# Own projection units spread in quarters over the RWKV tiles, and new orders for four engines

**Trace summary.** The page is one execution under the profiler, slowest core; times in us unless marked ns, Lnnn a source line. Parts: engine busy times, 40 slices in busy tenths (PEclk is TensorE's granted clock), DMA queues, the critical chain, the costliest instruction groups (busy, mean ns, idle before and its releaser), DMA issues. The chain is left out here.

```text
span 442.5 us, 14881 instructions; the slowest of 8 cores (437.8 to 442.5 us)
## 1 busy us (share of the span) xinstructions
PE 415.8 (94%) x6426; PEld 355.9 (80%) x6426; DVE 325.9 (74%) x501; ACT 244.3 (55%) x410; POOL 163.5 (37%) x182
## 2 busy tenths in 40 slices
PE   5999999999998999999999999999998999999993
PEld 5688888888997888878888888888887788888882
DVE  0991955554489668877869687786679899999993
ACT  3961000000046356767766667758535888787871
POOL 2845887322266635556455354630310000000000
PEclk9699999999999999999999999999999999999997
DMA  7978202111131000312121121213316999999901
GB/s 195 320 255 283 90 0 96 49 47 49 47 100 44 3 3 5 81 40 82 46 59 53 50 58 51 80 47 116 98 49 228 269 311 349 340 324 315 362 24 47
DMA packets 17841, 56.04 MB, mean 127 GB/s; under 512 B 3952, under 2 KB 3952, under 8 KB 17776
## 3 DMA queue, kind: packets, MB, share of 16 engines
q1 hardware_dynamic: 17776, 55.09, 39.3%
HBM read 54.56 MB, written 0.52 MB: 124 GB/s over the span
## 5 line engine op out<-in xcount | busy, mean ns | idle before, releaser
L1243 DVE TENSOR_TENSOR w_lo<-w_raw,w_hi 128x1024 fp32r<-128x1024 f32 x72 | 86.2, 1232 | 4.2 <-ACT w_hi L655 1.3
L655 ACT ACTIVATE w_hi<-w_raw 128x1024 fp32r<-128x1024 f32 x72 | 75.1, 1060 | 14.3 <-PE bank L1950 8.8
L655 ACT ACTIVATE wu_hi<-w_raw 128x1024 fp32r<-128x1024 f32 x20 | 20.8, 1053 | 78.7 <-PE bank L1579 58.9
L956 POOL TENSOR_TENSOR wu_lo<-w_raw,wu_hi 128x512 fp32r<-128x512 f32 (+1 forms) x20 | 43.1, 2159 | 56.8 <-ACT wu_hi L655 56.6
L655 ACT ACTIVATE GX<-bank 128x512 f32<-128x512 f32 (+1 forms) x80 | 39.8, 549 | 14.0 <-PE bank L1632 13.8
L1019 POOL TENSOR_TENSOR ss<-ss,neg_half 128x1 f32<-128x1 f32 (+1 forms) x3 | 2.8, 926 | 110.1 <-DVE ss L1534 92.1
L1243 DVE TENSOR_TENSOR ET<-bank,level 128x256 f32<-128x256 f32 x80 | 29.9, 414 | 13.8 <-PE bank L1632 13.6
L1632 PE MATMUL bank<-ET,GX 64*64 64x64 f32 x1280 | 31.8, 222 | 3.7 <-ACT GX L655 2.0
L1197 DVE TENSOR_TENSOR z_tmp<-bank,rs1b 128x512 f32<-128x512 f32 x17 | 11.0, 687 | 31.5 <-PE bank L1579 31.4
L1632 PEld LDWEIGHTS bank<-ET,GX 64*64 64x64 f32 x1280 | 27.5, 134 | 8.1 <-ACT GX L655 7.1
L1632 PE MATMUL bank<-GX,ET 64*64 64x128 f32 (+1 forms) x1024 | 32.0, 259 | 1.1 <-DVE ET L1243 0.8
(11 more groups left out here) (252 smaller groups left out, 1053.2 us busy)
## 6 DMA issues: line engine op xcount, KB each, us to landing
w_raw<-in_w_rest SPq DMA_DIRECT2D x56, 512.0 KB, 9.3
w_raw<-in_w_units SPq DMA_DIRECT2D x20, 512.0 KB, 10.0
w_raw<-in_w_rest SPq DMA_DIRECT2D x128, 64.0 KB, 2.3
xs<-in_x_t SPq DMA_DIRECT2D x8, 512.0 KB, 11.4
x<-in_x_own SPq DMA_DIRECT2D x1, 512.0 KB, 3.6
gf_s<-in_g_final SPq DMA_DIRECT2D x1, 512.0 KB, 7.5
out<-y_out SPq DMA_DIRECT2D x2, 256.0 KB, 2.2
w2a_s<-in_w2a SPq DMA_DIRECT2D x1, 256.0 KB, 15.6
```

The source lines that it names most:

```text
L655: return nc.scalar.activation(o, i, f, **kw)
L956: G.tensor_tensor(flat(wu_lo[n % UNIT_RING][:])[:, c], w_raw[n % RAW][:, c], flat(wu_hi[n % UNIT_RING][:])[:, c].bitcast(F32), ALU.subtrac ...
L1243: return V.tensor_tensor(o, a, b, op)
```

**Timings so far.**

| what | value |
|---|---|
| median time of three runs | 444.75 us |
| the profiled execution's time | 444.35 us |
| its span, first to last instruction | 442.5 us |
| TensorE busy over the span | 415.8 us (94%) |
| VectorE, ScalarE, GpSimd busy | 325.9, 244.3, 163.5 us |
| TensorE idle from 22 to 130 us | 0 us |
| TensorE idle from 130 to 290 us | 11.9 us (busy 148.15 of 160) |
| TensorE idle from 290 us to the end | 9.9 us (busy 143.06 of 153) |
| last own-unit matmul starts | 157.7 us |

**Reference program.**

```python
h = rms_norm(x, attn_norm_g[l])
z = h @ w_in[l]                      # q, k, v of the attention, and zr
zs = zr + (zr_prev - zr) * rwkv_mu[l]
attn_out = sliding_window_attention(q, ka, va, attn_sinks[l])
# RWKV-7, one step per token, per head:
sa = S @ a_t
S = S * w_t + sa b_t + v_t k_t
y_t = S @ r_t
x = x + jnp.concatenate([attn_out, rwkv_out], axis=-1) @ w_out[l]
x = x + jnp.square(jax.nn.relu(h @ w_up[l])) @ w_down[l]
return rms_norm(x, final_norm_g)
```

**Modification.** Units 9 to 11 stay in the head. Units 12 to 19 are cut into quarters of six matmuls and put at 32 places of the TensorE list inside tiles 0 to 5, each named by the step that it follows; their splits and evictions are placed in the same way in the other lists. Units 5 to 8 (now v for all tokens) are cut into quarters of twelve matmuls and mixed with the first steps of tile 0, which begins as soon as k and the low-rank inputs are there. The transposes of v go to PSUM bank 1. All four lists are in a new order. Buffers are laid out anew: own units take two weight buffers in turn, and the raw weight slots for the later stages are filled at other points.

```diff
-RK0, RV0, RWA = 0, 4, 8
+RK0, RWA, RV0 = 0, 4, 5
-RAW = 9
+RAW = 5
+SPARE = 4
+FIRST = 5
+IN_HEAD = 12
+def unit_buffer(n):
+    return n % UNIT_RING if n < N_ALL else (n - N_ALL) % 2
 PE_HEAD = [
-    ("proj", 9), ("proj", 10), ("lora", 0), ("proj", 11), ("ssq", 0), ("proj", 12), ("proj", 13), ("tr_v", 0),
-    ("proj", 14), ("rx", 0), ("proj", 15), ("proj", 16), ("proj", 17), ("proj", 18), ("lb", 0), ("ln", 0),
-    ("lora", 1), ("proj", 19), ("a0", 0), ("b0", 0), ("ssq", 1), ("lakv", 0), ("a1", 0), ("b1", 0),
...
+    ("q0", 5), ("q1", 5), ("lora", 0), ("q2", 5), ("ssq", 0), ("q3", 5), ("q0", 6), ("q1", 6), ("q2", 6),
+    ("q3", 6), ("q0", 7), ("q1", 7), ("q2", 7), ("rx", 0), ("q3", 7), ("q0", 8), ("q1", 8), ("q2", 8),
+    ("q3", 8), ("proj", 9), ("proj", 10), ("tr_v", 0), ("proj", 11), ("lb", 0), ("ln", 0), ("lora", 1),
...
+PE_FILL = [
+    (("a4", 0), ("p0", 12)), (("a5", 0), ("p1", 12)), (("a5", 0), ("p2", 12)), (("u0", 0), ("p3", 12)),
+    (("a4", 1), ("p0", 13)), (("tr_v", 2), ("p1", 13)), (("lb", 2), ("p2", 13)), (("ln", 2), ("p3", 13)),
...
+    (("as1", 4), ("p0", 18)), (("as1", 4), ("p1", 18)), (("as1", 4), ("p2", 18)), (("a1", 5), ("p3", 18)),
+    (("a4", 5), ("p0", 19)), (("a4", 5), ("p1", 19)), (("tr_v", 6), ("p2", 19)), (("u0", 5), ("p3", 19)),
+]
+DVE_FILL = [
+    (("E0", 1), ("ev", 12)), (("xw0", 1), ("lh", 12)), (("G0", 2), ("ev", 13)), (("ET4", 0), ("lh", 13)),
...
+ACT_FILL = [
+    (("ksq", 1), ("hi", 12)), (("ksq", 1), ("hi", 13)), (("tw", 3), ("hi", 14)), (("pe", 3), ("hi", 15)),
...
+POOL_FILL = [
+    (("kx", 1), ("lo", 12)), (("aa2", 1), ("lo", 13)), (("kx", 3), ("lo", 14)), (("kka", 4), ("lo", 15)),
...
+def in_order(head, tile_steps, tiles, tail, fill):
+    out = []
+    for at in head + [(step, i + t) for i in range(tiles) for step, t in tile_steps] + tail:
+        out += [at] + [step for anchor, step in fill if anchor == at]
+    return out
-    "tr_v": [("tr_v", 7)], "vt": [("vt", 7)], "tr_0": [("tr_0", 7)], "tr_1": [("tr_1", 7)], "bonus": [("bonus", 7)],
+    "tr_v": [("tr_v", 1)], "vt": [("vt", 7)], "tr_0": [("tr_0", 7)], "tr_1": [("tr_1", 7)], "bonus": [("bonus", 7)],
+MAKES["p0"] = [("own", 7)]
-SLOTS = [2, 3, 4, 5, 6, 7, 8, 9, 10, 11, 0, 1, 12, 13, 14, 15]
+SLOTS = [5, 6, 7, 8, 0, 1, 2, 3, 4, 9, 10, 11, 12, 13, 14, 15]
+                elif s >= RAW + SPARE:
+                    sp.wait_ge(dve_read, units_done(N_IN, 2))
                 elif s >= RAW:
-                    sp.wait_ge(proj_full, units_done(N_ALL if s < RAW + 3 else N_IN, 2))
+                    sp.wait_ge(z_ok, N_ALL)
+            def own_quarter(i):
+                def products(n):
+                    u_ = unit_buffer(n)
+                    if i == 0:
+                        pe.wait_ge(wu_hi_ok, n + 1)
+                        wait_low(pe, n)
+                        wait_bank(pe, "own", n)
+                    for k in range(i * KT // 4, (i + 1) * KT // 4):
+                        for s, (w, a) in enumerate(((wu_hi, h_hi), (wu_hi, h_lo), (wu_lo, h_hi))):
+                            o = M(bank("own")[:, 0:2 * P], w[u_][:, k, :], a[:, TILES // 2 - 1, k, :],
+                                  start=k == 0 and s == 0, stop=k == KT - 1 and s == 2, skip_group_check=True)
+                    if i == 3:
+                        o.then_inc(filled("own"), 1)
+                return products
+            def full_quarter(i):
+                def products(n):
+                    u_ = unit_buffer(n)
+                    if i == 0:
+                        pe.wait_ge(wu_hi_ok, n + 1)
+                        wait_low(pe, n)
+                        pe.wait_ge(dve_read, units_done(n - 1, 2))
+                    for k in range(i * KT // 4, (i + 1) * KT // 4):
+                        for s, (w, a) in enumerate(((wu_hi, h_hi), (wu_hi, h_lo), (wu_lo, h_hi))):
+                            last = k == KT - 1 and s == 2
+                            for h in range(2):
+                                o = M(unit_bank(n, h)[:], w[u_][:, k, :], a[:, 2 * h:2 * h + 2, k, :],
+                                      start=k == 0 and s == 0, stop=last, skip_group_check=True)
...
```

More of the change, by code:

```diff
@@ L70, with buffer_before @@
 AHEAD = 2
+IN_HEAD = 12
+def unit_buffer(n):
+    return n % UNIT_RING if n < N_ALL else (n - N_ALL) % 2
+def buffer_before(n):
+    return n - UNIT_RING if n < N_ALL + 2 else n - 2
 WARM = 15
@@ L78 @@
 PE_HEAD = [
-    ("proj", 9), ("proj", 10), ("lora", 0), ("proj", 11), ("ssq", 0), ("proj", 12), ("proj", 13), ("tr_v", 0),
-    ("proj", 14), ("rx", 0), ("proj", 15), ("proj", 16), ("proj", 17), ("proj", 18), ("lb", 0), ("ln", 0),
-    ("lora", 1), ("proj", 19), ("a0", 0), ("b0", 0), ("ssq", 1), ("lakv", 0), ("a1", 0), ("b1", 0),
-    ("tr_0", 0), ("a2", 0), ("b2", 0), ("rx", 1),
+    ("q0", 5), ("q1", 5), ("lora", 0), ("q2", 5), ("ssq", 0), ("q3", 5), ("q0", 6), ("q1", 6), ("q2", 6),
+    ("q3", 6), ("q0", 7), ("q1", 7), ("q2", 7), ("rx", 0), ("q3", 7), ("q0", 8), ("q1", 8), ("q2", 8),
+    ("q3", 8), ("proj", 9), ("proj", 10), ("tr_v", 0), ("proj", 11), ("lb", 0), ("ln", 0), ("lora", 1),
+    ("a0", 0), ("b0", 0), ("ssq", 1), ("a1", 0), ("b1", 0), ("tr_0", 0), ("lakv", 0), ("a2", 0), ("b2", 0),
+    ("rx", 1), ("a3", 0), ("b3", 0), ("as0", 0), ("tr_1", 0), ("b4", 0),
 ]
 PE_TILE = [
[3 rows of a table removed]
[3 rows of a table added]
 ]
@@ L90 @@
 PE_TAIL = [
[7 rows of a table removed]
[7 rows of a table added]
 ]
 DVE_HEAD = [
[5 rows of a table removed]
[4 rows of a table added]
 ]
 DVE_TILE = [
-    ("ET3", 0), ("at", 1), ("ET4", 0), ("kt", 1), ("E0", 1), ("G0", 1), ("xw0", 2), ("aa0", 2), ("st0", 0),
-    ("ET0", 1), ("ssm", 2), ("xw2", 2), ("cs", 2), ("ET1", 1), ("dm", 2), ("t2", 2), ("kk", 2), ("k2", 2),
-    ("ET2", 1), ("st1", 0),
+    ("ET4", 0), ("at", 1), ("kt", 1), ("E0", 1), ("G0", 1), ("st0", 0), ("xw0", 2), ("ET0", 1), ("ssm", 2),
+    ("aa0", 2), ("xw2", 2), ("cs", 2), ("ET1", 1), ("dm", 2), ("kk", 2), ("ET2", 1), ("t2", 2), ("st1", 0),
+    ("ET3", 1), ("k2", 2),
 ]
@@ L144 @@
 POOL_HEAD = [
[3 rows of a table removed]
+    ("kx", 0), ("lo", 6), ("rn", 0), ("lo", 7), ("lo", 8), ("lo", 9), ("aa2", 0), ("lo", 10), ("dp", 0),
+    ("kka", 0), ("lo", 11), ("pcb", 0), ("bt", 0), ("zero", 0), ("kx", 1), ("rn", 1), ("aa2", 1), ("dp", 1),
+    ("kka", 1),
 ]
 POOL_TILE = [
-    ("bt", 1), ("kx", 2), ("pca", 0), ("pcb", 1), ("Sd0", 0), ("Sd1", 0), ("rn", 2), ("aa2", 2), ("dp", 2),
-    ("kka", 2),
+    ("pca", 0), ("bt", 1), ("kx", 2), ("pcb", 1), ("Sd0", 0), ("rn", 2), ("Sd1", 0), ("aa2", 2), ("kka", 2),
+    ("dp", 2),
 ]
@@ L154 @@
 POOL_TAIL = [
-    ("bt", 7), ("pca", 6), ("pcb", 7), ("pca", 7), ("gg", 7), ("rt", 7), ("Sd0", 6), ("rk", 7), ("Sd1", 6),
-    ("Sd0", 7), ("bv", 7), ("var", 7),
-]
[L160 to L168, removed]
+    ("bt", 7), ("pca", 6), ("pcb", 7), ("pca", 7), ("gg", 7), ("rt", 7), ("rk", 7), ("Sd0", 6), ("bv", 7),
+    ("Sd1", 6), ("Sd0", 7), ("var", 7),
+]
+PE_FILL = [
[8 rows of a table added]
+]
+DVE_FILL = [
[4 rows of a table added]
+]
+ACT_FILL = [
+    (("ksq", 1), ("hi", 12)), (("ksq", 1), ("hi", 13)), (("tw", 3), ("hi", 14)), (("pe", 3), ("hi", 15)),
+    (("U1", 2), ("hi", 16)), (("xw1", 5), ("hi", 17)), (("U1", 3), ("hi", 18)), (("aa1", 6), ("hi", 19)),
+]
+POOL_FILL = [
+    (("kx", 1), ("lo", 12)), (("aa2", 1), ("lo", 13)), (("kx", 3), ("lo", 14)), (("kka", 4), ("lo", 15)),
+    (("bt", 4), ("lo", 16)), (("aa2", 5), ("lo", 17)), (("kka", 5), ("lo", 18)), (("dp", 6), ("lo", 19)),
+]
+def in_order(head, tile_steps, tiles, tail, fill):
[3 more added lines that the diff above has]
+    return out
+PE_ORDER = in_order(PE_HEAD, PE_TILE, PE_TILES, PE_TAIL, PE_FILL)
+DVE_ORDER = in_order(DVE_HEAD, DVE_TILE, DVE_TILES, DVE_TAIL, DVE_FILL)
+ACT_ORDER = in_order(ACT_HEAD, ACT_TILE, ACT_TILES, ACT_TAIL, ACT_FILL)
+POOL_ORDER = in_order(POOL_HEAD, POOL_TILE, POOL_TILES, POOL_TAIL, POOL_FILL)
 RU_BANKS, S_BANK = (4, 5), 6
@@ L186 @@
         MAKES[f"b{_k}"] = [(f"e{_g}_{_k}", _g) for _g in range(2)]
-FIRST_LORA = [("lora_w", 7), ("lora_a0", 3)]
 def made_by(step, t):
-    return FIRST_LORA if step == "lora" and t == 0 else MAKES.get(step, ())
-BANK = {name: b for makes in (*MAKES.values(), FIRST_LORA) for name, b in makes}
+    return MAKES.get(step, ())
+BANK = {name: b for makes in MAKES.values() for name, b in makes}
 BANK_USES = {b: [(name, t) for step, t in PE_ORDER for name, to in made_by(step, t) if to == b] for b in range(8)}
@@ L200 @@
 READER = {
-    "lora_w": ("xw0", 1, 1), "lora_a": ("aa0", 1, 1), "lora_a0": ("aa0", 1, 1), "ss": ("ssm", 1, 1), "rx": ("kk", 1, 1),
+    "lora_w": ("xw0", 1, 1), "lora_a": ("aa0", 1, 1), "ss": ("ssm", 1, 1), "rx": ("kk", 1, 1),
     "tr_0": ("KB_tok", 2, 1), "tr_1": ("KB_tok", 2, 2), "tr_v": ("V_tok", 1, 1),
@@ L252 @@
 TURN = 3
-SOON = 3
 def units_done(n, parts):
@@ L291, in build @@
         w_raw = [r(f"w_raw{i}", [P, D]) for i in range(RAW)]
+        SPARE_AT = r.at
+        w_raw += [r(f"w_raw{RAW + i}", [P, D]) for i in range(SPARE)]
```

(121 more changed lines are left out.)

**Outcome.** The edit saved 1.0% of the run time.

The change makes the kernel about 1% faster. The ratio to the kernel before, timed beside it on the same chip, is 0.9898 (95% interval 0.9872 to 0.9924); with 444.61 us for the kernel before (median of six executions) that is 440.1 us, 4.5 us less. The plain median of the changed kernel's six executions is 446.28 us, because in three of them one die ran at a lower clock and took some per cent longer; the ratio leaves these out, and the other three took 438.33, 440.39 and 441.94 us.

What follows compares the result with a forecast made beforehand. The prediction took TensorE to set the time where the change acts, with idle waits in the tiles to fill. From 444.75 us it took 6 us gained and 2 us given back: 440.75, predicted as 440.8 us, range 435.5 to 446.5.

Steps and rivals of the forecast that it cites:

- 6 us gained in the tiles: Tiles 0 to 5: 5 us of TensorE's idle time filled by own units, plus about 1 us from pipeline latency.
- TensorE sets the time, in the head it hardly waits, and work moved out of the head saves nothing there: From the full-width units' end to the last tile's end TensorE is busy 27 to 28 of every 30 us.
- waits of at most 0.5 us in the tiles: TensorE's 11.9 us idle from 130 to 290 us: waits for ScalarE's and VectorE's evictions on each tile's chain.
- Half of the idle time is filled, 5 us: Tiles 0 to 5: 32 quarters of 0.7 us, in fixed queue places, fill 5 us of some 10 us of waits.
- 1 us more from latency that counts as busy: In the tiles, about 1 us gained on TensorE from pipeline latency that the profile counts as busy.
- 2 us are given back: Chain work on VectorE and ScalarE comes later at times; tile 0 has only three own units to hide the shift: 2 us.
- VectorE has 12 us more to do over six tiles: Eight half products of 0.92 us, with evictions and two shifts, add about 12 us to VectorE over six tiles.
- Later weight loads do not matter: The later weight loads should cost nothing, since the queue is nearly idle in the tiles.
- The strongest way to a slower time: VectorE and ScalarE limit the tiles; each of six grows 1.5 us beyond TensorE's work, 449 us; any slower result: 0.23.
- 22 us by the forecast's estimate: TensorE work moved into tiles 0 to 5: eight own units of about 2.7 us, as 32 quarters of 0.7 us.

**Why the prediction was right, and where it was not.**

The forecast was 440.8 us, from 6 us gained in the tiles less 2 us given back; the changed kernel takes 440.1 us (ratio 0.9898, 0.9872 to 0.9924). The main cause is the one forecast: own projection work fills TensorE's waits in the tiles. TensorE's idle time from 130 to 290 us fell from 11.85 to 5.93 us, while its busy time over the span stayed at 415.8 and 415.7 us. With the eight units put back in the head, and all orders of the tiles kept as changed, that idle time was 13.95 us and the kernel took about 447.1 us (ratio 1.0057, 1.0029 to 1.0085). So with the new orders, moving the units is worth 7.1 us, and the new orders without it lose 2.5 us against the kernel before. That the time came out so close is in part luck: the terms of the sum were off one by one, and their errors cancel.

- *TensorE sets the time, in the head it hardly waits, and work moved out of the head saves nothing there.* Right up to 130 us: TensorE was idle for 0 us from 22 to 130 us before and for 0.13 us after. But 2.7 of the 11.85 us after 130 us were waits of the own units themselves, in the head, for VectorE's evictions (`zo`, `z_own`), up to 1.4 us at a time. The forecast took them for waits of at most 0.5 us in the tiles.
- *Half of the idle time is filled, 5 us.* 5.9 us went, all of it behind 160 us, where 9.12 us became 3.15 us: two thirds of what the tiles had. The reason given for only half, that quarters stand in fixed places, points the right way, but the forecast did not see how much depends on the cut. With the units whole, at the place of their first quarter, the idle time from 130 to 290 us was 13.7 us and the kernel took about 445.4 us (ratio 1.0017, 0.9991 to 1.0043): 5.3 us more, the whole gain. The wait for ScalarE's copy to `VU`, gone in the changed kernel, was back at 3.4 us. In this kernel waits of 0.2 to 0.5 us were filled by a piece of 0.9 us behind the product that each waits for, and not by one of 3 us somewhere in the tile.
- *1 us more from latency that counts as busy.* Wrong: busy time went down by 0.2 us only. That term should have been nought.
- *2 us are given back, because VectorE and ScalarE are later on the chain and tile 0 has less behind which to hide the last full unit's shift.* Half of it came, and by another way. TensorE does wait for VectorE in tile 0, 2.3 us for `ET` and `G` while VectorE was busy 9.6 us of the 10 from 130 to 140 us, but that only takes the place of the 2.7 us of own-unit waits from before. What is lost is 1.0 us in tile 7 and the tail: from the first doubling product of tile 7 to the product that waits for `m_hi` it takes 36.9 us in place of 35.9 us, with 1.2 us of waiting for `va_tok`, the copy of the attention's v, in place of 0.2 us. It is the new order of the tail, which the sum had no term for, and not the moved load: with the units back in the head, or whole in the tiles, the same stretch took 36.9 us too.
- *VectorE has 12 us more to do over six tiles.* Not more: its products for own units took 12.5 us from 130 to 290 us before, all of it ahead of 160 us, and 12.6 us after. Its whole busy time there went down, from 123.8 to 120.9 us, and over the span from 325.9 to 318.1 us. This is not what made the kernel faster, though. With the units back in the head VectorE had 320.8 us and the kernel was slower than before, and with the old lists of the tiles and the quarters it had 317.5 us and the kernel took about 465.7 us.
- *Later weight loads do not matter.* Right: 109.8 and 109.9 us from the last write of `m_hi` to the end.
- *The strongest way to a slower time: the filled gaps come back as waits for evictions, 449 us.* (Six tiles of 1.5 us on top of 440.75 would be 449.75.) It did not happen with the new lists, but it is real. With the old lists of the tiles and tail on all engines and the same quarters at the same anchors, TensorE waited 8.5 us for `VU`, its clock fell, and the kernel took about 465.7 us (ratio 1.0475, 1.0444 to 1.0506). The forecast took the new lists as given and did not price them: the quarters gained only in lists arranged around them.

What stays open: how much the old lists would give with anchors chosen for them, what the mixing of units 5 to 8 with the first steps of tile 0 is worth by itself, and whether VectorE's new list does its part through GpSimd or only through TensorE's evictions. In the two runs with whole units the other lists still stood as arranged for quarters, so some of their loss may be that mismatch.

**What to carry to other kernels.**

Where an in-order engine that sets the pace waits in many short pieces, cut independent work into pieces of about the size of a wait and put each right behind the instruction whose result another engine must first copy; the same work uncut gained nothing here. Budget the gain by the idle time of the stretch into which the work goes (9.1 us from 160 to 290 us, of which 6.0 us went), not by the amount of work moved (22 us by the forecast's estimate), and look at whose waits they are: 2.7 us more stood in the stretch that the work left. Latency inside busy time gave nothing here. Compare two profiles from the same instruction to the same instruction: a fixed window from 290 to 330 us showed a loss of 2.0 us where 1.0 us was lost. Arrange the lists of all engines together with the pieces: here pieces in lists made without them cost 21 us, and the new lists without the pieces 2.5 us, while both together gained 4.5 us.

**What the runs showed of the hardware.**

Long waits of TensorE were paid twice here. With the old lists and the quarters, TensorE was busy 6.5 of 10 us from 160 to 170 us, with one wait of 2.6 us, and the mean granted clock (as a share of the full clock) was 0.89 there and 0.60 in the next 10 us, so part of the time it ran at the lower of its two levels, 1.2 and 2.4 GHz; over the run the busy time rose by 12.4 us with no matmul added. The Trainium skill, "TensorE: Matmul & The Clock Gate", section "What's actually happening", says that the gate follows how busy the engine has been; these runs agree. In the changed kernel, where no wait in the tiles was longer than 1.2 us, the clock was 1.00 in every stretch of the tiles, also behind 10 us with 7.9 us busy.

VectorE's products with both inputs in SBUF took longer when they started while GpSimd worked. Groups over the whole span, first of the kernel before, then of the changed kernel (busy us, mean ns):

```profile
L1297 DVE SCALAR_TENSOR_TENSOR k<-k,zT 128x512 f32<-128x512 f32 x8 | 8.2, 1021 | 0.0
L1292 DVE SCALAR_TENSOR_TENSOR k<-aa,vecs 128x512 f32<-128x512 f32 x8 | 5.4, 680 | 0.0
L1243 DVE TENSOR_TENSOR kk<-kk,bank 128x512 f32<-128x512 f32 x8 | 5.4, 675 | 0.1
```

```profile
L1345 DVE SCALAR_TENSOR_TENSOR k<-k,zT 128x512 f32<-128x512 f32 x8 | 5.5, 682 | 0.0
L1340 DVE SCALAR_TENSOR_TENSOR k<-aa,vecs 128x512 f32<-128x512 f32 x8 | 8.7, 1090 | 6.7 <-POOL aa L1111 6.6
L1292 DVE TENSOR_TENSOR kk<-kk,bank 128x512 f32<-128x512 f32 x8 | 5.4, 680 | 0.8 <-PE bank L1600 0.7
```

The one product went from 1021 to 682 ns, and its neighbour from 680 to 1090 ns: the stretch moved with the order, and did not vanish. The product with one input in PSUM stayed at 675 and 680 ns. One tile of the changed kernel shows GpSimd beside the longer product and not beside the other, VectorE first (start, us):

```profile
182.73 1.32 DVE L1340 SCALAR_TENSOR_TENSOR k<-aa,vecs 128x512 f32<-128x512 f32 x1
186.68 0.68 DVE L1345 SCALAR_TENSOR_TENSOR k<-k,zT 128x512 f32<-128x512 f32 x1
```

```profile
182.23 1.28 POOL L1088 TENSOR_TENSOR rt<-aa,kk 128x512 f32<-128x512 f32 x1 [1.22 <-DVE kk L1292]
183.46 1.74 POOL L1088 TENSOR_TENSOR xw<-dm,xw 128x512 f32<-128x512 f32 x1
```

In the kernel before, the first of the two started at 200.38 us, 0.16 us ahead of a GpSimd product; it kept its 0.68 us, and GpSimd's took 1.66 us. The Trainium skill, "SBUF — State Buffer", section "Who interferes with whom", states that a VectorE instruction with two SBUF inputs contends with a GpSimd instruction that reads SBUF, and that one with at most one SBUF input, outside the 2-port modes, does not; these rows agree. The 7.8 us that VectorE saved over the span did not set the time: with the units back in the head it had saved 5.1 us, and that kernel was slower than the kernel before.
